# Gate and query weight blocks in another order, and the heads' turns with it

**Profile.** How to read it: one execution, slowest core, us unless ns; L and a number is a source line. 1 busy time by engine, 2 the same in 40 slices (tenths; PEclk the granted TensorE clock), 3 DMA queues, 4 the chain that set the end, 5 groups by cost and what they waited for, 6 DMA issues and landing times. The chain is left out here.

```text
span 927.1 us, 14180 instructions; the slowest of 8 cores (916.3 to 927.1 us)
## 1 busy us (share of the span) xinstructions
PE 848.5 (92%) x5514; PEld 777.9 (84%) x5514; DVE 584.4 (63%) x873; ACT 526.0 (57%) x1099; POOL 162.0 (17%) x267
## 2 busy tenths in 40 slices
PE   4989968998989999999999999988999988889797
PEld 4979967997989899999999998968999766667675
DVE  4444339858687355554555554466788389999965
ACT  4575447565665555545555464444555566767753
POOL 0001004011212322323232232311121110000000
PEclk9989988999999999999999999999999999999999
DMA  8875236673652100000010000065777598888885
GB/s 216 252 242 182 92 113 216 185 221 114 211 175 70 46 24 24 24 24 24 23 47 24 24 24 23 1 226 136 235 244 237 165 286 265 253 256 285 259 249 196
DMA packets 41618, 137.06 MB, mean 148 GB/s; under 512 B 7888, under 2 KB 8336, under 8 KB 39760
## 3 DMA queue, kind: packets, MB, share of 16 engines
q1 hardware_dynamic: 32480, 103.12, 36.1%
q10 hardware_dynamic: 9072, 33.03, 11.3%
HBM read 135.09 MB, written 1.05 MB: 147 GB/s over the span
## 5 line engine op out<-in xcount | busy, mean ns | idle before, releaser
L137 DVE TENSOR_TENSOR second_w_lo<-second_w_raw,second_w_hi 128x1024 fp32r<-128x1024 f32 x136 | 165.8, 1242 | 43.6 <-ACT second_w_hi L130 43.3
L130 ACT ACTIVATE second_w_hi<-second_w_raw 128x1024 fp32r<-128x1024 f32 x136 | 136.9, 1050 | 38.8 <-DMA second_w_raw<-in_second_blocks 18.5
L149 PE MATMUL la_kv<-kv_w_hi,c_hi 128*128 128x256 f32 x512 | 147.5, 288 | 0.4 <-DVE la_v_lo L1320 0.4
L150 PE MATMUL la_kv<-kv_w_lo,c_hi 128*128 128x256 f32 x512 | 144.6, 282 | 0.0
L151 PE MATMUL la_kv<-kv_w_hi,c_lo 128*128 128x256 f32 x512 | 144.6, 282 | 0.0
L159 PE MATMUL q_banks<-q_x_both,q_query_w_hi 128*128 128x384 f32 x320 | 98.0, 374 | 15.0 <-DVE q_query_w_lo L137 8.7
L149 PEld LDWEIGHTS la_kv<-kv_w_hi,c_hi 128*128 128x128 f32 x512 | 97.4, 190 | 1.7 <-DVE la_v_lo L1320 0.6
L150 PEld LDWEIGHTS la_kv<-kv_w_lo,c_hi 128*128 128x128 f32 x512 | 97.7, 191 | 0.9
L151 PEld LDWEIGHTS la_kv<-kv_w_hi,c_lo 128*128 128x128 f32 x512 | 97.6, 191 | 0.0
L149 PE MATMUL kl_banks<-kl_latent_w_hi,kl_x_hi 128*128 128x288 f32 x256 | 78.6, 307 | 13.4 <-DVE kl_latent_w_lo L447 12.0
L160 PE MATMUL q_banks<-q_x_both,q_query_w_lo 128*128 128x192 f32 x320 | 81.8, 256 | 0.0
(11 more groups left out here) (277 smaller groups left out, 2099.5 us busy)
## 6 DMA issues: line engine op xcount, KB each, us to landing
second_w_raw<-in_second_blocks SPq DMA_DIRECT2D x73, 512.0 KB, 6.2
second_w_raw<-in_second_blocks ACTq DMA_DIRECT2D x63, 512.0 KB, 6.3
ring<-in_gate_blocks SPq DMA_DIRECT2D x40, 512.0 KB, 4.7
ring<-in_x_rows SPq DMA_DIRECT2D x8, 1024.0 KB, 5.5
kv_w_raw<-in_ukv_blocks SPq DMA_DIRECT2D x16, 512.0 KB, 3.6
x_place<-in_x_tiles SPq DMA_DIRECT2D x6, 1024.0 KB, 6.3
ring<-in_uq_blocks SPq DMA_DIRECT2D x16, 384.0 KB, 3.3
kl_raw<-in_latent_blocks SPq DMA_DIRECT2D x8, 576.0 KB, 13.5
```

The lines of the kernel that those rows point to most:

```text
L130: self.nc.scalar.activation(hi, raw, ACT.Copy).then_inc(self.hi_made, 1)
L137: self.nc.vector.tensor_tensor(lo, raw, hi.bitcast(F32), ALU.subtract).then_inc(self.lo_made, 1)
L149: nc.tensor.matmul(to, a_hi, b_hi, start=clear, stop=False, skip_group_check=True)
L150: nc.tensor.matmul(to, a_hi, b_lo, start=False, stop=False, skip_group_check=True)
```

**Starting point.**

| | us |
|---|---|
| median of 3 runs | 928.53 |
| lowest, highest | 928.3, 999.87 |
| profiled execution, its own time | 928.85 |
| profiled execution, span of the slowest core | 927.1 |
| spans of the 8 cores | 916.3 to 927.1 |
| granted clock, mean of each core | 0.978 to 0.985 |
| TensorE busy (slowest core) | 848.5 (92%) |
| VectorE, ScalarE, GpSimd busy | 584.4, 526.0, 162.0 |
| queries' stage, first and last matrix product | 141.5 to 291.6 |

**Computes.**

```python
h = rmsnorm(x, norm_g)
c_q, c_kv, k_r, gate = jnp.split(h @ w_in, [512, 1024, 1088], axis=-1)
q = (rmsnorm(c_q, q_norm_g) @ w_uq).reshape(B, S, 16, 128 + 64)
q_n = rmsnorm(q[..., :128], qn_g)
q_r = rope(rmsnorm(q[..., 128:], qr_g), cos, sin)
...
o = chunk_causal_attention(concat(q_n, q_r), k_cat, v, 192 ** -0.5)
x = x + (o.reshape(B, S, 2048) * silu(gate)) @ w_o
```

**Patch.** The slabs are listed gates first and then pairs, and a string of 56 letters says which comes next: a gate (or c) block for g, a query block for q. The two blocks of a pair stand next to each other or up to three places apart, and other pairs' and gate blocks come between pairs. Every pair is turned behind the fourth block that follows its last one (`end_of[s] + 3`, where `end_of` is one past the last block). The waits follow: a pair's product waits for the split of the pair two before it, its turn for its own copies alone. The wait that starts the loads of the next stage goes by the last pair's end.

```diff
@@ -531,15 +531,17 @@
         self.io, self.keep = io, keep
         gate_slab = lambda i: ("gate", i, io["gate_blocks"], (i + 1) * (KD // PER_BLOCK), KD)
         self.slabs = [("c", 0, io["gate_blocks"], 0, KD), gate_slab(0)]
-        for i in range(self.PAIRS_A):
-            self.slabs.append(("q", i, io["uq_blocks"], i * (KR // PER_BLOCK), KR))
-            if i % self.TRIPLE == self.TRIPLE - 1 or i == self.PAIRS_A - 1:
-                self.slabs.append(gate_slab(i // self.TRIPLE + 1))
+        self.slabs += [gate_slab(i) for i in range(1, SUB)]
+        self.slabs += [("q", i, io["uq_blocks"], i * (KR // PER_BLOCK), KR) for i in range(self.PAIRS_A)]
+        of_slab = lambda s: [(s, k) for k in range(0, self.slabs[s][4], PER_BLOCK)]
+        wide = iter([sk for s in range(SUB + 1) for sk in of_slab(s)])
+        narrow = iter([sk for s in range(SUB + 1, len(self.slabs)) for sk in of_slab(s)])
         self.plan, blocks = [], []
-        for s, (kind, i, w, first, kt) in enumerate(self.slabs):
-            for k in range(0, kt, PER_BLOCK):
-                self.plan.append((s, kind, i, k, kt))
-                blocks.append(block(w, first + k // PER_BLOCK, PER_BLOCK))
+        for turn in "g" * 16 + "qq" + "ggqggqggqgg" + "qq" + "ggqggqggqgg" + "qq" + "gqgqgqgqgggg":
+            s, k = next(wide if turn == "g" else narrow)
+            kind, i, w, first, kt = self.slabs[s]
+            self.plan.append((s, kind, i, k, kt))
+            blocks.append(block(w, first + k // PER_BLOCK, PER_BLOCK))
         self.ws = WeightStream(nc, "query_w", keep["ring"], blocks, 6, early=2)
         self.x, self.x_squares = (keep["x_place"][:, n * KD * LIVE:(n + 1) * KD * LIVE].rearrange("p (k n) -> p k n", n=LIVE)
                                   for n in range(2))
@@ -614,8 +616,7 @@
                 at(end_of[s] + 1, "sum", i)
                 at(end_of[s] + 2, "norm", i)
                 at(end_of[s] + 2, "rotate", i)
-                gate_at = next(end_of[z - 1] for z in range(s, len(slabs)) if slabs[z][0] == "gate")
-                at(gate_at + ((3, 5, 7) if i + TRIPLE < PAIRS_A + 1 else (4, 6))[i % TRIPLE], "turn", i)
+                at(end_of[s] + 3, "turn", i)
             elif kind == "gate":
                 at(min(end_of[s], len(plan) - 1), "scale", i)
                 at(min(end_of[s] + 1, len(plan) - 1), "silu", i)
@@ -626,10 +627,6 @@
 
         def turn_bank(i):
             return SUB + i % 2 * 2
-
-        def last_below(i, end):
-
-            return max((m for m in range(end) if m % 2 == i % 2), default=-1)
 
         def sync(sp):
             for n in range(PARTS):
@@ -690,7 +687,7 @@
                 pe.wait_ge(q_rotated, i + 1)
                 pe.wait_ge(n_normed, i + 1)
 
-                pe.wait_ge(q_copied, 2 * last_below(i, min((i // TRIPLE + 1) * TRIPLE, PAIRS_A)) + 2)
+                pe.wait_ge(q_copied, 2 * i + 2)
                 if i >= 2:
                     pe.wait_ge(q_split, 2 * i - 2)
                 for rope, (a, b) in enumerate(kinds):
@@ -713,10 +710,7 @@
                         pe.wait_ge(c_split, SUB)
                         pe.wait_ge(rq_ready, 1)
                     if i >= 2:
-                        pe.wait_ge(q_copied, 2 * i - 2)
-                    turned = last_below(i, i // TRIPLE * TRIPLE)
-                    if turned >= 0:
-                        pe.wait_ge(q_split, 2 * turned + 2)
+                        pe.wait_ge(q_split, 2 * i - 2)
                 for kk in range(k, k + PER_BLOCK):
                     if kind == "q":
                         for t, rows in tiles:
@@ -948,7 +942,7 @@
                         rest_turn(m)
 
         self.q_split, self.gate_added, self.gate_made = q_split, gate_added, gate_made
-        self.gates, self.queries_end = sum(slab[0] == "gate" for slab in slabs), end_of[len(slabs) - 2]
+        self.gates, self.queries_end = SUB, end_of[len(slabs) - 1]
         return sync, gpsimd, tensor, scalar, vector
 
 
```

**Outcome.** The edit cost 3.0% of the run time.

The change makes the kernel slower: 957.5 us median of 4 runs (956.97 to 957.91), against 930.02 us before, and the ratio of the two is 1.0296, 95% interval [1.0276, 1.0316]. That is 27.5 us.

What follows compares the result with a forecast made beforehand. TensorE, busy over 90% of the queries' stage, was taken to set the pace. 20 us of new stalls less 8 us saved gave +12 us, all on the path: 940 us predicted, range 925 to 952.

Steps and rivals of the forecast that it cites:

- The place of the loss: In the queries' stage, TensorE stalls at each pair's turn, whose rotation ends after the four blocks' time of about 9.0 us.
- the length of the chain: From a pair's last block to the end of its rotation: estimated 12.5 us without the next pair's squares between.
- The size of the waits: TensorE's stalls at the turns: some 15 us for pairs 0, 1, 2 and 4, 5 us for 3, 5 and 6.
- The last pair: At the last pair's turn: no weights stand ahead of it, so it should be in time.
- The saving: In the queries' stage, spreading query blocks among gate blocks removes nearly all 6.1 us of weight waits, with clock loss: 8 us.
- the clock's part of it: In the queries' stage, some loss of clock going with the weight waits, counted within the 8 us saved.
- 20 us of new stalls less 8 us is +12 us: Queries' stage: stalls at the turns minus the saving on weight waits, +12 us, all of it on the path.
- The case named against the forecast: In the queries' stage, weights land early, the chain shrinks to some 9 us, turns hardly stall: 921 us; no chance given.

**Why the prediction was right in direction and too low in size.**

The forecast was 940 us, between 925 and 952; the kernel went from 930.02 to 957.5 us. The main cause: each pair's turn was put behind the fourth block after its last one, about 9 us later, while the chain of copy, squares, sums, power, norm and rotation takes 12.9 us or more from the copy on. TensorE therefore waits at seven of the eight turns, 23.0 us on the median core (24.3 on the slowest), and behind most of these waits it works for a while at 1.2 instead of 2.4 GHz, which costs another 8.2 us of busy time on the median core (10.9 on the slowest). With only VectorE's sums, norm and rotation moved ahead of the late weight blocks the chain took 8.4 us, the turns' wait 1.4 us, and the kernel 928.43 us, the time of before (ratio 0.9988 [0.9972, 1.0005]).

Point by point:

- The place of the loss, a wait of the turns for the rotation, was right. So, nearly, was the length of the chain: 12.5 us were estimated from the row of a pair before, and 12.9, 13.1, 13.5 and 14.0 us were measured for the four pairs that no other turn delayed.
- The size of the waits was near, and rather low. With the pairs counted from 0 to 7, about 3.6 us each were forecast for pairs 0, 1, 2 and 4, 15 in all, and about 1.7 us each for pairs 3, 5 and 6, 5 in all. TensorE's timeline of the slowest core has the turns of pairs 0 to 6 in this order, with the wait in brackets:

```profile
205.96 1.97 PE L699 MATMUL q_banks<-ident,q_q_rows 128*128 128x128 f32 x8 [4.72 <-DVE q_q_rows L904]
...
227.07 1.97 PE L699 MATMUL q_banks<-ident,q_q_rows 128*128 128x128 f32 x8 [4.10 <-DVE q_q_rows L904]
...
248.09 1.97 PE L699 MATMUL q_banks<-ident,q_q_rows 128*128 128x128 f32 x8 [4.45 <-DVE q_q_rows L904]
...
261.63 1.09 PE L699 MATMUL q_banks<-ident,q_q_rows 128*128 128x128 f32 x8 [1.44 <-DVE q_q_rows L904]
...
281.17 1.97 PE L699 MATMUL q_banks<-ident,q_q_rows 128*128 128x128 f32 x8 [5.32 <-DVE q_q_rows L904]
...
295.48 1.09 PE L699 MATMUL q_banks<-ident,q_q_rows 128*128 128x128 f32 x8 [1.89 <-DVE q_q_rows L904]
...
309.28 1.09 PE L699 MATMUL q_banks<-ident,q_q_rows 128*128 128x128 f32 x8 [2.38 <-DVE q_q_rows L904]
```

  The four long ones make 18.6 us and the three short ones 5.7. The same eight transposes take 1.97 us behind the long waits and 1.09 behind the short ones, which is the clock once more. The last pair was to be in time and was. The two longest waits belong to the two longest chains, and the estimate had left out what stands in these: the gate's own work, in the 13.5 us of pair 0 on ScalarE (a table load of 1.28 us and the SiLU of 0.85) and in the 14.0 us of pair 4 on VectorE (the gate's sum and scale, 0.95 us each).
- The saving was put at 8 us: 6.1 us of waits for rounded weights and the clock that goes with them. The waits for weights, a median of 5.8 us over the cores, are indeed gone. But the clock's part of it, some 2 us, did not come; the clock went the other way.
- The step that failed is the sum "20 us of new stalls less 8 us is +12 us". It has no term for the clock behind the new waits, although the prediction counted a gain of clock for taking away the old ones. On the slowest cores the same matrix products took 109.39 us of busy time instead of 98.47, with a granted clock of 0.87 instead of 0.98: 10.9 us, and 8.2 us on the median core. With products put into the waits, so that TensorE stayed at work and the clock at 0.96, the kernel was 7.4 us faster than the changed one in spite of the added work. On the median core the stage grew by 23.8 us. Its idle time rose by 15.9 us, where the sum had 20 us of new waits less 6.1 us of old ones, or 13.9; its busy time rose by 8.2 us, where the sum had a gain of about 2. So some 10 of the 12 us that the sum lacks in the stage are the clock, and 2 are the longer waits. On the slowest core, by which the kernel's time goes, the stage grew by 28.4 us.
- The case named against the forecast, weights that land early and shorten the chain to 9 us, so that the kernel takes 921 us, did not happen. VectorE began the second of the weight rests ahead of the sums 5.9 us after the pair's copy (219.96 - 214.11), as it had in the kernel before (235.63 - 229.70). ScalarE, which rounds the block first, had waited 2.10 us for it to land. The program loads a place of the ring only when TensorE has used its block; that this is why the blocks came no earlier is argued from the program and was not tested.
- The saving by the new order was put too high besides. With the deadline met in both, by the same earlier sums, the new order and the old one took 0.9988 and 1.0000 of the time before, a difference of 1.1 us, good to some 2.7. The wait for weights, 6.7 us in the old order, was gone in the new one, and waits for PSUM banks, for a turn and for the gate's sum, 5.1 us together on the slowest core, stood in its place.

What stays open: what lies behind the stage took 3.1 us more on the median core (633.0 to 636.2 us), in the one profiled execution of each kernel, though on the slowest cores nothing is left over (28.4 us in the stage, 28.5 us in the span). The same part took 633.2 to 634.7 us in the four kernels of the experiments, so a part of it is scatter, and nothing was run for the rest.

**What to carry to other kernels.**

When work is pulled forward on the engine that sets the pace, its new place is a deadline: add up the whole chain that must come before it, as the other engines' in-order queues run it and with what stands ahead of each step there, and compare it with the time until that place. If the chain is late, the cheap repair can be in the other engine's order and not in the pacing engine's: here two places in VectorE's order were worth all of the 27.5 us (928.43 us, the time of before), while a turn one block later gave 16 us of the waits back and met a bank wait of 6 us. And count an idle gap of TensorE at more than its length where the traces show a lower clock behind such gaps.

**What the runs showed of the hardware.**

- The granted clock stood at 0.50 (1.2 GHz) in the 4 us from 228 to 232, behind a wait of 4.10 us, and at 0.99 again from 232 on. TensorE was busy all through those 4 us, so the profile's busy share shows nothing of it: a pair of products of 384 and 192 columns started every 0.53 us instead of every 0.285 us.
- Shorter waits did it too. In the kernel with turns one block later, a wait of 2.46 us that ended at 199.00 on core 0 was followed by a granted clock of 0.57 from 200 to 204. In the changed kernel, on core 7, a wait of 2.38 us that ended at 309.28 was followed by 0.57 from 310 to 314, one of 1.89 us that ended at 295.48 by 0.71 from 298 to 302, and one of 1.44 us that ended at 261.63 by 1.00.
- The length of a wait alone did not tell what followed. In the kernel before, on core 0, a wait of 1.84 us that ended at 220.46 was followed by 0.69 from 222 to 226, and one of 1.85 us that ended at 259.09 by 1.00 from 259 to 266.
- More work made the kernel faster: 112 added matrix products of 384 columns, put where TensorE would have waited, took 7.4 us off.
